# Hybrid SSD and convolution block: the softplus of the next quad cut into three pieces, and the split of its cumulative sums taken from PSUM

## The edit

In half 0 of slots 5 to 7 the 17 operations of `dt_b` are no longer in one run ahead of `yoff_ev(c1)`. The first five stay there; four follow after `raw_ev(b + 4)`; the last eight come at the end of the half, after `raw_ev(b + 5)`. In `cum_ev` the copy of the sums into `t3f` is left out: the bf16 parts and the difference are taken from PSUM, the first remainder is kept in a free part of the same PSUM bank, and the last part is written by the subtraction itself, so that six operations are left of eight.

```diff
--- before.py
+++ after.py
@@ -156,7 +156,7 @@
     dtq = [sb(nc, st, f"dtq{j}", [128, 64], F32) for j in range(2)]
     ex_in = sb(nc, st, "ex_in", [128, 3, 64], F32)
     ex = [sb(nc, st, f"ex{j}", [128, 3, 64], F32) for j in range(2)]
-    T3, t3f, t3r = sb(nc, st, "T3", [64, 3, 128], BF16), sb(nc, st, "t3f", [64, 128], F32), sb(nc, st, "t3r", [64, 128], F32)
+    T3 = sb(nc, st, "T3", [64, 3, 128], BF16)
     MT = [big[:, j, :].bitcast(BF16).rearrange("p (h l) -> p h l", h=16) for j in range(2)]
     yt = [big[:, 2 + j, :] for j in range(2)]
     lq = [big[:, 4, 0:512], big[:, 4, 512:1024], big[:, 5, 0:512]]
@@ -517,11 +517,6 @@
             tkd.wait(e)
             e.tensor_tensor(out=w_[:, 0:n], in0=v_[:, 0:n], in1=w_[:, 0:n], op=ALU.min).then_inc(v_ok, 1)
 
-        def soft_b(dst, n):
-
-            soft_b1(n)
-            return soft_b2(dst, n)
-
         def soft_b1(n):
 
             tkd.mark(e.tensor_scalar_add(out=z_[:, 0:n], in0=e_[:, 0:n], scalar1=2.0))
@@ -536,12 +531,18 @@
                                      op0=ALU.mult, op1=ALU.add))
 
         def soft_b2(dst, n):
-            k = n // 16
-            for cf in (1.0 / 7.0, 1.0 / 5.0, 1.0 / 3.0, 1.0):
+            soft_b3(n, (1.0 / 7.0, 1.0 / 5.0, 1.0 / 3.0, 1.0))
+            return soft_b4(dst, n)
+
+        def soft_b3(n, coefficients):
+            for cf in coefficients:
                 tkd.wait(e)
                 tkd.mark(e.tensor_tensor(out=p_[:, 0:n], in0=p_[:, 0:n], in1=w_[:, 0:n], op=ALU.mult))
                 tkd.wait(e)
                 tkd.mark(e.tensor_scalar_add(out=p_[:, 0:n], in0=p_[:, 0:n], scalar1=cf))
+
+        def soft_b4(dst, n):
+            k = n // 16
             tkd.wait(e)
             tkd.mark(e.tensor_tensor(out=p_[:, 0:n], in0=p_[:, 0:n], in1=z_[:, 0:n], op=ALU.mult))
             tkd.mark(e.tensor_scalar_max(out=v_[:, 0:n], in0=v_[:, 0:n], scalar1=0.0))
@@ -558,27 +559,32 @@
             if q >= 5:
                 e.wait_ge(ex_ok, q - 4)
                 e.wait_ge(t3_st, 16 * (q - 4))
+            rest = g.PS[3][0:64, 384:512]
             tkd.mark(e.tensor_copy(out=ex_in[:, 0:2, :], in_=g.PS[3][:, 0:128].rearrange("p (a b) -> p a b", a=2)))
-            tkd.mark(e.tensor_copy(out=t3f[:, :], in_=g.PS[3][0:64, 128:256]))
-            tkd.wait(e)
-            e.tensor_tensor(out=ex_in[:, 2, :], in0=ex_in[:, 1, :], in1=ex_in[:, 0, :], op=ALU.subtract).then_inc(exi_ok, 1)
-            tkd.mark(e.tensor_copy(out=T3[:, 0, :], in_=t3f[:, :]))
-            tkd.wait(e)
-            tkd.mark(e.tensor_tensor(out=t3r[:, :], in0=t3f[:, :], in1=T3[:, 0, :], op=ALU.subtract))
-            tkd.wait(e)
-            tkd.mark(e.tensor_copy(out=T3[:, 1, :], in_=t3r[:, :]))
-            tkd.wait(e)
-            tkd.mark(e.tensor_tensor(out=t3r[:, :], in0=t3r[:, :], in1=T3[:, 1, :], op=ALU.subtract))
-            tkd.wait(e)
-            e.tensor_copy(out=T3[:, 2, :], in_=t3r[:, :]).then_inc(t3_ok, 1)
+            tkd.mark(e.tensor_copy(out=T3[:, 0, :], in_=g.PS[3][0:64, 128:256]))
+            tkd.wait(e)
+            e.tensor_tensor(out=ex_in[:, 2, :], in0=g.PS[3][:, 64:128], in1=ex_in[:, 0, :], op=ALU.subtract).then_inc(exi_ok, 1)
+            tkd.mark(e.tensor_tensor(out=rest, in0=g.PS[3][0:64, 128:256], in1=T3[:, 0, :], op=ALU.subtract))
+            tkd.wait(e)
+            tkd.mark(e.tensor_copy(out=T3[:, 1, :], in_=rest))
+            tkd.wait(e)
+            e.tensor_tensor(out=T3[:, 2, :], in0=rest, in1=T3[:, 1, :], op=ALU.subtract).then_inc(t3_ok, 1)
 
         def dt_b(q):
 
+            dt_b1(q)
+            soft_b3(64, (1.0 / 7.0, 1.0 / 5.0, 1.0 / 3.0, 1.0))
+            dt_b4(q)
+
+        def dt_b1(q):
             e.wait_ge(e_ok, q - 2)
+            soft_b1(64)
+
+        def dt_b4(q):
             if q >= 6:
                 e.wait_ge(yd, 2 * 4 * (q - 5))
             e.wait_ge(cum, q - 3)
-            soft_b(dtq[q % 2], 64).then_inc(adt_ok, 1)
+            soft_b4(dtq[q % 2], 64).then_inc(adt_ok, 1)
 
         def xdd_pre(c):
             e.wait_ge(xT, c + 1)
@@ -786,15 +792,20 @@
                 if b is not None:
                     raw_ev(b + 3)
                 if b is not None and h == 0:
-                    dt_b(s)
+                    dt_b1(s)
                 yoff_ev(c1)
                 if b is not None:
                     raw_ev(b + 4)
+                if b is not None and h == 0:
+                    soft_b3(64, (1.0 / 7.0, 1.0 / 5.0))
                 yd_add(c1)
                 if c1 < 31:
                     s_add(c1)
                 if b is not None:
                     raw_ev(b + 5)
+                if b is not None and h == 0:
+                    soft_b3(64, (1.0 / 3.0, 1.0))
+                    dt_b4(s)
 
 
         for c in (30, 31):
```

## The computation

```python
xbc = silu(causal_depthwise_conv(concat([xs, bm, cm]), ssm_conv_w, ssm_conv_b))
dt  = softplus(dt_raw + dt_bias)
a   = -exp(a_log)
xdt  = xh * dt                                     # per chunk of 128
a_cs = cumsum(dt * a)
ldec = exp(where(causal, a_cs[l] - a_cs[s], -inf))
y_diag = ((C B^T) * ldec) @ xdt
states = B^T @ (exp(a_cs[-1] - a_cs) * xdt)
h      = h * exp(a_cs[-1]) + states
y      = y_diag + exp(a_cs) * (C @ h_prev) + d_skip * xh
yz = rmsnorm(y * silu(z))                          # then the conformer group, the output
                                                   # projection and two layer norms
```

## The kernel as it stood

| what | number |
|---|---|
| time, median of 3 (lowest to highest) | 1255.94 us (1254.38 to 1257.09) |
| profiled execution: time, span of its slowest core (core 7) | 1258.43 us, 1256.9 us |
| spans of the 8 cores | 1232.7 to 1256.9 us |
| busy share of the span: PE, DVE, ACT, POOL | 76%, 58%, 38%, 40% |
| window 310 to 560 us, PE waits at L1073 for ACT x_c_s L857 | 14.2 us in 5 waits, longest 6.1 |
| the same, PE at L1073 for DVE raw_s L507 | 12.7 us in 9 waits, longest 2.2 |
| the same, PE at L1060 for DVE raw_s L507 | 11.1 us in 5 waits, longest 2.6 |

### One profiled run, no edit

The page is one execution under the profiler, slowest core; times in us unless marked ns, Lnnn a source line. Parts: engine busy times, 40 slices in busy tenths (PEclk is TensorE's granted clock), DMA queues, the critical chain, the costliest instruction groups (busy, mean ns, idle before and its releaser), DMA issues. The chain is left out here.

```text
span 1256.9 us, 19999 instructions; the slowest of 8 cores (1232.7 to 1256.9 us)
## 1 busy us (share of the span) xinstructions
PE 954.8 (76%) x6250; PEld 485.8 (39%) x6250; DVE 724.2 (58%) x1441; ACT 479.8 (38%) x646; POOL 504.6 (40%) x505
## 2 busy tenths in 40 slices
PE   1786989878788788687846698897653878888863
PEld 1343545333344334344425455473521233333321
DVE  3667866436647756648644635444242347777775
ACT  3553544333444544444320160624324323333222
POOL 5433612002525544536300040503223647777744
PEclk9897999997999999999867899898877889999986
DMA  9665210000000000254164111011732952221001
GB/s 216 138 140 113 69 34 12 0 5 2 17 5 19 19 4 18 33 90 65 32 91 100 27 34 33 18 36 31 104 54 69 241 136 84 84 84 51 34 34 67
DMA packets 98446, 76.80 MB, mean 61 GB/s; under 512 B 60518, under 2 KB 87398, under 8 KB 98344
## 3 DMA queue, kind: packets, MB, share of 16 engines
q1 hardware_dynamic: 75672, 55.73, 16.2%
q0 software_dynamic: 21520, 19.74, 11.2%
q10 hardware_dynamic: 1152, 0.06, 0.1%
HBM read 78.20 MB, written 17.04 MB: 76 GB/s over the span
## 5 line engine op out<-in xcount | busy, mean ns | idle before, releaser
L1060 PE MATMUL bank<-hT_s,W_s 128*128 128x512 bf16 x512 | 132.6, 406 | 35.3 <-DVE raw_s L507 25.0
L1485 POOL TENSOR_TENSOR nn_s<-nn_s,CL_s 128x1024 f32<-128x1024 f32 x16 | 37.7, 2355 | 233.1 <-DVE nn_s L1556 233.1
L1073 PE MATMUL bank<-raw_s,diag_s 128*128 128x512 bf16 x352 | 95.0, 394 | 27.6 <-ACT x_c_s L857 14.9
L507 DVE CAST raw_s<-bank 128x512 bf16<-128x512 f32 x88 | 61.4, 697 | 80.6 <-PE bank L1060 80.6
L857 ACT ACTIVATE x_c_s<-bank,c4b_s 128x512 bf16<-128x512 f32 x78 | 53.7, 689 | 129.3 <-PE bank L1073 129.1
L1684 PE MATMUL bank<-Wcg_s,hT_s 128*128 128x512 bf16 x256 | 68.9, 418 | 40.9 <-ACT gy_s L1611 40.9
L1649 PE MATMUL bank<-hT_s,W_s 128*128 128x512 bf16 x384 | 93.6, 394 | 6.4 <-PEq L92 6.4
L1670 PE MATMUL bank<-W_s,ut_s 128*128 128x128 bf16 x1024 | 72.8, 234 | 29.6 <-DMA ut_s<-U_dram 17.2
L1060 PEld LDWEIGHTS bank<-hT_s,W_s 128*128 128x128 bf16 x512 | 49.3, 102 | 101.7 <-issue 57.9
L1670 PEld LDWEIGHTS bank<-W_s,ut_s 128*128 128x128 bf16 x1024 | 68.0, 106 | 32.9 <-issue 31.0
L2035 PE MATMUL bank<-W_s,hT_s 128*128 128x512 bf16 x256 | 71.5, 430 | 6.8 <-PEq L92 3.6
(11 more groups left out here) (269 smaller groups left out, 2127.2 us busy)
## 6 DMA issues: line engine op xcount, KB each, us to landing
xin_s<-xa SPq DMA_DIRECT2D x32, 512.0 KB, 7.1
xr_s<-xa SPq DMA_DIRECT2D x16, 512.0 KB, 8.3
out<-h_s SPq DMA_DIRECT2D x16, 512.0 KB, 3.4
ut_s<-U_dram SPq DMA_DIRECT2D x32, 136.0 KB, 3.6
YS_dram<-xn_s SPq DMA_DIRECT2D x16, 256.0 KB, 2.8
W_s<-w_in POOLq DMA_DIRECT2D x4, 1024.0 KB, 13.3
W_s<-w_out POOLq DMA_DIRECT2D x2, 2048.0 KB, 24.6
ys_s<-YS_dram SPq DMA_DIRECT2D x8, 512.0 KB, 6.8
```

Of the source, the lines that this page charges most:

```text
L507: e.tensor_copy(out=raw[n % 3][:, 3:515], in_=g.PS[0][:, :]).then_inc(raw_ok, 1)
L1060: ins = e.matmul(g.PS[0][:, :], lhsT=w, rhs=g.hT[:, q % 4, k, :], start=(k == 0), stop=(k == 7))
L1073: ins = e.matmul(g.PS[1][:, :], lhsT=diag4[:, m, k, :], rhs=raw[n % 3][:, k:k + 512], start=(k == 0), stop=(k == 3))
```

## Forecast, written ahead of the run

TensorE was taken as busiest in slots 5 to 7, stopped by raw blocks late from DVE. Removed waits of 6.4 us plus 1 us of smaller terms gave 7.4 us, so 1248.5 us, range 1243 to 1254.

## Measured

The changed kernel took 1241.72 us (median of 4 runs, 1240.05 to 1246.81) against 1256.51 us for the kernel before beside it. Disturbed runs are left out of the ratios, though not of the medians.

What follows compares the result with a forecast made beforehand.

Steps and rivals of the forecast that it cites:

- removed waits: Slots 5 to 7, convolution of block b+4: TensorE's idle of 2.21, 2.08 and 2.07 us should go, 6.4 us.
- smaller terms: Slot 7's lower clock (0 to 1.7 us) and cum_ev's difference (about 1 us in two slots); together 1 us counted likely.
- the softplus out of TensorE's way: Slots 5 to 7: twelve softplus operations, 3.5 us, leave DVE's path before block b+4's convolution; 6.4 us gained.
- The eight operations at the end of the half: Before xdt_ev: the last eight softplus operations take about 2.5 us against 2.04 us of DVE idle; nothing charged.
- the half microsecond over: Before xdt_ev: the moved operations' excess over DVE's idle time should fit the next projection's slack; nothing charged.
- the term of `cum_ev`: In cum_ev: difference took 1.34 us instead of about 0.23; from PSUM maybe not held, about 1 us in two slots.
- lower clock: Slot 7: four matmuls after the wait took 1.87 us instead of 1.02; may go with it, 0 to 1.7 us.
- The rival, that the moved pieces would land on GpSimd's multiplications: Each slot: moved pieces and shifted evacuations stretched 1 us or more at several places; about 1260 us; chance of slower 0.09.

## Looking back

### Why the prediction was right in its direction and too small

The forecast was 1248.5 us, by 6.4 us of removed waits and 1 us of smaller terms; the measured ratio of 0.9895 (0.9857 to 0.9933) is 13.2 us. Two causes make it, and each was shown by itself: the softplus out of TensorE's way, 9.3 us alone, and a `cum_ev` whose difference GpSimd no longer holds, 3.9 us on top of that.

**The softplus out of TensorE's way: right, with its size.** The prediction said that TensorE waited 2.21, 2.08 and 2.07 us in the three slots for a raw block, because DVE did twelve small operations ahead of it, and that all three waits would go. They did: the convolution's idle time for raw blocks fell from 12.8 to 6.3 us in the main slots, by 6.5. With the softplus in pieces alone the kernel took 1248.62 us, ratio 0.9926 (0.9901 to 0.9952). That is 9.3 us by its middle; the 6.5 are inside the interval. In the traces the main slots were shorter by 8.8 us: these 6.5, and a net 2.3 of shorter waits for ScalarE and shorter matmuls.

**The eight operations at the end of the half cost nothing.** The prediction put them at about 2.5 us against 2.04 us of idle time, and charged nothing for the half microsecond over, on the guess that the next projection has slack. The traces agree: in slot 6 the eight took 2.25 us, `xdt` began 0.2 us later behind the transposes that it reads, and TensorE's next projections did not wait for it; the first one behind it that waits for DVE waits 1.90 us, before and after.

**The step that failed is the size of the term of `cum_ev`.** The prediction read the stretched difference rightly, 1.34 us for work of 0.23 with ScalarE's exponential waiting behind it, and said that read from PSUM it might not be held. It then priced this by the difference's own length, "about 1 us in each of two slots", and cut that, together with a lower clock, to 1 us in all. It should have followed the chain: DVE's list stands behind the held operation, ScalarE's `ex_exp` and then its `silu` behind that, and TensorE's convolution behind the `silu`. On top of the softplus in pieces, the new `cum_ev` was worth 3.9 us (0.9926 - 0.9895, x 1255) where 1 had been counted. The traces, with 4.8 us in the main slots as a whole, show 3.9 in the two halves in which it had been held: slot 5's second half went from 46.8 to 44.0 us and slot 6's from 43.2 to 42.1 (means of the cores). The price did not follow the excess on DVE. In slot 5 `cum_ev` had been 1.1 us over its usual 2.35 on six cores, and the half went from their 47.5 us to 44.5 on six cores of the changed kernel, 3.0 us less, 1.1 of them less waiting for the `silu` and about 1.5 shorter matmuls (mean granted clock 0.95 of full speed after 0.92). In slot 6 it had been 2.8 us over, and the half became 1.1 us shorter.

With the new `cum_ev` alone, the softplus in one run, the kernel took 1246.82 us, ratio 0.9935 (0.9910 to 0.9960), 8.2 us less, and the convolutions' wait for the `silu` fell from 14.0 to 7.1 us. Not all of that is the hold of `cum_ev`: about 2.8 of these 6.9 us, and 3.5 us of the main slots' 7.9, lie in the second half of slot 7, where `cum_ev` had not been held before; there four cores got another operation through before GpSimd began to multiply, and four did not.

**The cause inside `cum_ev` is the operand and not the count.** With one operand put back, the difference reading both inputs from SBUF, the kernel took 1247.23 us, ratio 0.9929: nearly all of what `cum_ev` adds was gone, with six operations still. The difference was then held again while GpSimd multiplied, for 1.34 us in slots 5 and 6, whose second halves were 1.9 and 3.9 us longer than in the changed kernel; in slot 6 a part of this comes with a multiplication by `cbm` (C B^T) that was held as well on five cores. With the two operations added again, but fed from PSUM, it took 1242.99 us, ratio 0.9896, the same as the changed kernel.

That holding shows in the kernel before as ends that coincide: the difference ended 0.08 us after GpSimd's multiplication, the cast behind it (1.93 us instead of 0.21) 0.06 us after the next one. The Trainium skill, "SBUF — State Buffer", section "Who interferes with whom", states the rule: a VectorE instruction with two SBUF inputs contends with a GpSimd instruction that reads SBUF, one with at most one SBUF input outside the two-port modes does not, and the one that comes second is blocked for the whole instruction of the first. This case's traces agree for the difference in slots 5 and 6, 1.34 us with two SBUF inputs and 0.23 us with one. They differ from the rule in slot 7 of the run with one operand put back, where the difference was held 6.34 us, through three multiplications and a load's issue and not one instruction. The same section of the Trainium skill names casts among those that can enter a two-port mode; the cast from SBUF that took 1.93 us fits that, but no run here took it by itself.

**The lower clock, counted at 0 to 1.7 us, gave nothing in the sum.** TensorE was busy for 253.2 us in the main slots before and after. The slow stretches moved between halves: on core 3 the second half of slot 6 went from 39.66 us busy at a mean granted clock of 0.91 of full speed to 35.85 us at 1.00, while in the second half of slot 7 the median over the cores rose from 37.5 to 40.5 us.

**The rival, that the moved pieces would land on GpSimd's multiplications, did not come.** None of the moved operations was held (0.19 to 0.23 us each in slot 6). What remains held is above all DVE's multiplication of the decays by `cbm` (8.1 to 8.3 us for a pair in slot 7, usually 1.3), and short copies of raw columns; both were held before too.

What stays open: the two parts overlap by about 4 us (9.3 + 8.2 against 13.2). The intervals of the three ratios are each about 6 to 10 us wide, so this may be partly scatter; the trace has an overlap of 3 us in the main slots (8.8 + 7.9 against 13.6).

### What to carry to other kernels

An operation that takes six times its usual length can be a wait that the profile books as busy time: look at what GpSimd does at its end. Price it by what queues behind it on the other engines, TensorE above all, and not by its own excess; here an excess of 1.1 us on DVE cost 3.0 us of one half of a slot, one of 2.8 us cost 1.1 us of another, and a hold of 6.34 us with another operation held there otherwise cost nothing. Where an intermediate lies in PSUM anyway, reading one operand there can be worth more than saving operations, and a chain of small operations is best cut so that a block that TensorE waits for comes between the pieces.

### What the runs showed that was not expected

How long a held operation is held depends on what GpSimd has queued, and whether it is held at all turned, in one case here, on a tenth of a microsecond. In slot 7 GpSimd also issues weight loads between its multiplications, and one DVE operation was held there through three multiplications and an issue, 6.3 to 8 us, while in slot 6 the held difference was released at the end of the multiplication that it met. In the run with the new `cum_ev` alone, core 4's first pair of multiplications by `cbm` in slot 7 began 1.52 us ahead of GpSimd's and was through, `cum_ev` behind it took its usual time, and only the second pair was held (DVE's timeline, then GpSimd's, of that core):

```profile
512.11 1.29 DVE L616 TENSOR_TENSOR xin_s<-xin_s,cbm_s 128x512 bf16<-128x512 f32 x2 [0.72 <-ACT xin_s L879]
...
515.07 6.31 DVE L616 TENSOR_TENSOR xin_s<-xin_s,cbm_s 128x512 bf16<-128x512 f32 x2
```

```profile
513.63 3.78 POOL L410 TENSOR_TENSOR xdd_s<-xdt_s,ex_s 128x1024 bf16<-128x1024 bf16 x2
```

On core 0 of the same run the first pair was 1.42 us ahead and took 8.56 us, with `cum_ev` behind it; why it was held with this lead is not shown:

```profile
509.87 8.56 DVE L616 TENSOR_TENSOR xin_s<-xin_s,cbm_s 128x512 bf16<-128x512 f32 x2 [0.72 <-ACT xin_s L879]
```

```profile
511.29 3.78 POOL L410 TENSOR_TENSOR xdd_s<-xdt_s,ex_s 128x1024 bf16<-128x1024 bf16 x2
```

TensorE's wait for ScalarE in that half was 0.6 us on core 4 and 6.2 on core 0, and the half took 42.6 us against 50.4. In the changed kernel it takes 48.3 to 50.0 on all cores.
